# A decoder trunk's scan: the skip term as a diagonal matmul, and two elementwise jobs moved to ScalarE

### What does this kernel compute?

```python
proj = h @ w_in
z, xbc, dt_raw, sc_b, sc_c, sc_h, gate_ssd, gate_sc = _split(proj, ...)
xbc_c = silu(causal_dwconv(xbc, ...) + ssd_conv_b)
xs, bs, cs = _split(xbc_c, [1024, 512, 512])
dt = softplus(dt_raw + ssd_dt_bias)
y, s_new = ssd_scan(xh, dt, a, bs, cs, s_ssm)   # chunks of 128 tokens
y = y + xh * ssd_d[:, None]                     # the skip term
y = y * silu(z)
y = group_rmsnorm(y, ssd_norm, 4)               # 4 groups of 256 channels
y_ssd = y @ w_out_ssd

# in ssd_scan, in each chunk of 128 tokens, 16 heads of 64 channels:
acum = cumsum(dt * a)
decay = exp(where(mask, acum[l] - acum[s], -inf))
y_diag = (C @ B.T * decay) @ (x * dt)
y_off = C @ state_in * exp(acum)
state = exp(acum[-1]) * state_in + (B * exp(acum[-1] - acum)).T @ (x * dt)
```

### What was edited?

In `ssd_chunk`:

- The skip term leaves VectorE. Once per tile eight diagonal matrices `diagD` are made (eight VectorE multiplications of the identity), and in each chunk eight bf16 matmuls of 128x128 add `diag(D) @ x` to `y_ps`. The two VectorE operations L935 and L937 (multiply by D, add `y_ps`) go; the gate's multiplication reads `y_ps` directly.
- `rhs_cum` was one GpSimd operation of 128x512 per group. It is now four ScalarE activations of 128x128 (copy with a scale per partition), 16 per chunk.
- The multiplication by the norm's weight was one VectorE operation of 128x1024 (L949). It is now eight ScalarE activations of 128x128, after those that give `g_rstd`.
- `g_v` goes; `g_rstd` is computed in place.

```diff
@@ -678,6 +678,9 @@
         proj_chunks(w_in, l, C_Z, 8, hT, R_hT, nt, consume_z)
 
         handoff(R_pre, R_rc + R_r2)
+        for j in range(8):
+            P.op("dve", lambda e, j=j: e.tensor_scalar(out=diagD[:, j, :], in0=ident_f, scalar1=vecsT[:, j, V_DP(l):V_DP(l) + 1], scalar2=None, op0=ALU.mult),
+                 reads=[R_const, R_tab], writes=[R_diagD])
         for ci in range(nchunk):
             ssd_chunk(l, k, ci, samp, v)
         if pend_evac:
@@ -857,8 +860,9 @@
             rb = g % 2
             R_ps = pb(rb).rearrange("p (h f) -> p h f", h=4)
             hs = slice(4 * g, 4 * g + 4)
-            P.op("pool", lambda e: e.tensor_tensor(out=rhs_cum[rb][:], in0=U_f[v].unsqueeze(1).to_broadcast([128, 4, 128]),
-                 in1=da_tok[:, hs].unsqueeze(2).to_broadcast([128, 4, 128]), op=ALU.mult), reads=[R_datok, R_const], writes=[R_rc[rb]])
+            for hh in range(4):
+                P.op("act", lambda e, hh=hh: e.activation(out=rhs_cum[rb][:, hh, :], in_=U_f[v], func=AF.Copy, scale=da_tok[:, 4 * g + hh:4 * g + hh + 1]),
+                     reads=[R_datok, R_const], writes=[R_rc[rb]])
             P.op("pool", lambda e: e.tensor_tensor(out=rhs2[rb][:], in0=MB_f[v].unsqueeze(1).to_broadcast([128, 4, 128]),
                  in1=nacum[:, hs].unsqueeze(2).to_broadcast([128, 4, 128]), op=ALU.subtract), reads=[R_nacum, R_const], writes=[R_r2[rb]])
             P.op("pe", lambda e: e.matmul(pb(rb), lhsT=ones_f, rhs=rhs_cum[rb][:].rearrange("p a b -> p (a b)"), start=True, stop=True),
@@ -893,10 +897,13 @@
                 yb = 2 + (j // 4)
                 osl = y_ps[64 * half:64 * half + 64, j, :]
                 last = (not has_state) and (not samp)
-                P.op("pe", lambda e, h=h, hh=hh, osl=osl, last=last: e.matmul(osl, lhsT=xdt_tok[:, h, :], rhs=MT[rb][:, hh, :], start=(not samp), stop=last, skip_group_check=samp),
+                if half == 0:
+                    P.op("pe", lambda e, j=j: e.matmul(y_ps[:, j, :], lhsT=diagD[:, j, :], rhs=xbc_c[:, j, cols], start=(not samp), stop=False, skip_group_check=samp),
+                         reads=[R_diagD, R_xc[j]], writes=[BANK[yb]], inc=False)
+                P.op("pe", lambda e, h=h, hh=hh, osl=osl, last=last: e.matmul(osl, lhsT=xdt_tok[:, h, :], rhs=MT[rb][:, hh, :], start=False, stop=last, skip_group_check=samp),
                      reads=[R_xdt, R_MT[rb]], writes=[BANK[yb]], inc=(hh == 3))
                 if has_state:
-                    P.op("pe", lambda e, h=h, hh=hh, osl=osl: e.matmul(osl, lhsT=sT_bf[:, h, :], rhs=Cp_all[:, h, :], start=False, stop=True),
+                    P.op("pe", lambda e, h=h, hh=hh, osl=osl, half=half: e.matmul(osl, lhsT=sT_bf[:, h, :], rhs=Cp_all[:, h, :], start=False, stop=True),
                          reads=[R_sTbf[g], R_Cp[g]], writes=[BANK[yb]], inc=(hh == 3))
             if not samp:
                 S_ps = pb(7, 256, 256 * (g % 2))
@@ -932,22 +939,20 @@
         stage2b(3)
         if samp:
             ssd_sample_state(l, y_ps)
-        P.op("dve", lambda e: e.tensor_tensor(out=yg[:], in0=xbc_c[:, 0:8, cols], in1=vecsT[:, :, V_DP(l):V_DP(l) + 1].to_broadcast([128, 8, 128]), op=ALU.mult),
-             reads=R_xc[0:8] + [R_tab], writes=[R_yg])
-        P.op("dve", lambda e: e.tensor_tensor(out=yg[:], in0=yg[:], in1=y_ps, op=ALU.add), reads=[R_yg, BANK[2], BANK[3]], writes=[R_yg])
-        P.op("dve", lambda e: e.tensor_tensor(out=yg[:], in0=yg[:], in1=sz[:, :, cols], op=ALU.mult), reads=[R_yg, R_sz], writes=[R_yg])
+        P.op("dve", lambda e: e.tensor_tensor(out=yg[:], in0=y_ps, in1=sz[:, :, cols], op=ALU.mult), reads=[BANK[2], BANK[3], R_sz], writes=[R_yg])
         P.op("act", lambda e: e.activation(out=y_sq[:], in_=yg[:], func=AF.Square), reads=[R_yg], writes=[R_ysq])
         gn_ps = pb(6).rearrange("p (g f) -> p g f", g=4)
         for g in range(4):
             for q in range(2):
                 P.op("pe", lambda e, g=g, q=q: e.matmul(gn_ps[:, g, :], lhsT=ones_b[:], rhs=y_sq[:, 2 * g + q, :], start=(q == 0), stop=(q == 1)),
                      reads=[R_ysq, R_cb], writes=[BANK[6]], inc=(g == 3 and q == 1))
-        P.op("act", lambda e: e.activation(out=g_v[:].rearrange("p a b -> p (a b)"), in_=pb(6), func=AF.Ln, bias=EPS, scale=1.0 / 256),
-             reads=[BANK[6]], writes=[R_gv])
-        P.op("act", lambda e: e.activation(out=g_rstd[:].rearrange("p a b -> p (a b)"), in_=g_v[:].rearrange("p a b -> p (a b)"), func=AF.Exp, scale=-0.5),
-             reads=[R_gv], writes=[R_grstd])
-        P.op("dve", lambda e: e.tensor_tensor(out=yg[:], in0=yg[:], in1=vecsT[:, :, V_SSDN(l):V_SSDN(l) + 1].to_broadcast([128, 8, 128]), op=ALU.mult),
-             reads=[R_yg, R_tab], writes=[R_yg])
+        P.op("act", lambda e: e.activation(out=g_rstd[:].rearrange("p a b -> p (a b)"), in_=pb(6), func=AF.Ln, bias=EPS, scale=1.0 / 256),
+             reads=[BANK[6]], writes=[R_grstd])
+        P.op("act", lambda e: e.activation(out=g_rstd[:].rearrange("p a b -> p (a b)"), in_=g_rstd[:].rearrange("p a b -> p (a b)"), func=AF.Exp, scale=-0.5),
+             reads=[R_grstd], writes=[R_grstd])
+        for j in range(8):
+            P.op("act", lambda e, j=j: e.activation(out=yg[:, j, :], in_=yg[:, j, :], func=AF.Copy, scale=vecsT[:, j, V_SSDN(l):V_SSDN(l) + 1]),
+                 reads=[R_yg, R_tab], writes=[R_yg])
 
         def evac_tail():
             P.op("dve", lambda e: e.tensor_tensor(out=ynT[:, :, cols].rearrange("p (g q) c -> p g q c", q=2), in0=yg[:].rearrange("p (g q) c -> p g q c", q=2),
```

More of the change, by code:

```diff
@@ L328, in build_program @@
     y_sq = A.alloc("y_sq", [128, 8, 128], BF16)
-    g_v = A.alloc("g_v", [128, 4, 128], F32)
+    diagD = A.alloc("diagD", [128, 8, 128], BF16)
     g_rstd = A.alloc("g_rstd", [128, 4, 128], F32)
@@ L348, in build_program @@
     R_MT = [Res("MT0"), Res("MT1")]; R_cd = Res("cd")
-    R_yg = Res("yg"); R_dt1 = R_yg; R_dt2 = R_yg; R_acc = [Res("acc0"), Res("acc1")]; R_ysq = Res("y_sq"); R_gv = Res("g_v"); R_grstd = Res("g_rstd")
+    R_yg = Res("yg"); R_dt1 = R_yg; R_dt2 = R_yg; R_acc = [Res("acc0"), Res("acc1")]; R_ysq = Res("y_sq"); R_gv = Res("g_v"); R_diagD = Res("diagD"); R_grstd = Res("g_rstd")
     R_sT = [Res(f"sT{g}") for g in range(4)]; R_sTbf = [Res(f"sTbf{g}") for g in range(4)]; R_tmpS = Res("tmpS")
@@ L353, in build_program @@
     s0A_sem = P.new_sem("s0A_sem"); s0T_sem = P.new_sem("s0T_sem"); cs_sem = P.new_sem("cs_sem"); cs_sem2 = P.new_sem("cs_sem2")
-    SSD_RES = [R_dtok, R_datok, R_nacum, R_Btok, R_xdt, R_xdtd, R_cbm] + R_rc + R_r2 + R_Eoff + R_Cp + R_E + R_MT + [R_cd,
+    SSD_RES = [R_dtok, R_datok, R_nacum, R_Btok, R_xdt, R_xdtd, R_cbm] + R_rc + R_r2 + R_Eoff + R_Cp + R_E + R_MT + [R_cd, R_diagD,
                R_yg, R_ysq, R_gv, R_grstd] + [R_tmpS, R_s0A, R_s0T, R_Bm, R_daexp, R_cdA, R_csx, R_css]
```

### What did one profiled run look like?

The page is one execution under the profiler, slowest core; times in us unless marked ns, Lnnn a source line. Parts: engine busy times, 40 slices in busy tenths (PEclk is TensorE's granted clock), DMA queues, the critical chain, the costliest instruction groups (busy, mean ns, idle before and its releaser), DMA issues.

```text
span 6081.3 us, 69391 instructions; the slowest of 8 cores (6034.9 to 6081.3 us)
## 1 busy us (share of the span) xinstructions
PE 4246.0 (70%) x22832; PEld 2043.6 (34%) x22832; DVE 2170.3 (36%) x3660; ACT 1528.5 (25%) x2931; POOL 896.1 (15%) x1206
## 2 busy tenths in 40 slices
PE   2897857657485841588889897584757767138988
PEld 1443423223232331344335443232323323134533
DVE  1112154545545442211222213555454544222222
ACT  2102052424224220210222214233241423003032
POOL 0000022131312110000000001313121131010000
PEclk9999977869596865699899999596977868568998
DMA  6454615335061655545333244260715336463434
GB/s 128 77 94 77 104 32 87 67 52 101 14 115 25 104 105 120 103 78 94 63 66 62 53 72 71 35 111 7 125 28 87 66 53 114 109 132 62 73 56 104
DMA packets 195537, 475.61 MB, mean 78 GB/s; under 512 B 15690, under 2 KB 86090, under 8 KB 195086
## 3 DMA queue, kind: packets, MB, share of 16 engines
q0 software_dynamic: 114336, 415.61, 39.7%
q1 hardware_dynamic: 80852, 55.56, 3.0%
HBM read 858.83 MB, written 27.85 MB: 146 GB/s over the span
## 4 chain that ended last, share of the span: by engine, by line
PE 54%; DMA 14%; DVE 13%; ACT 10%; issue 7%; POOL 1%; SPq 1%; DVEq 0%; ACTq 0%; POOLq 0%
PE psum L400 47%; DMA ws<-w_in 5%; DMA ws<-ffn_w_gu 3%; PE psum L864 3%; DVE yg L632 3%; DMA yg<-s0A_in 3%; DMA ssm_s_out<-yg 2%; ACT hT_st L511 2%; DVE MT L874 1%; ACT Eoff L866 1%; POOL rhs_cum L860 1%; PE psum L502 1%; ACT n_sq L500 1%; DVE E_t L867 1%; ACT hT L511 1%
## 5 line engine op out<-in xcount | busy, mean ns | idle before, releaser
L400 PE MATMUL psum<-hT_st,ws 128*128 128x512 bf16 (+1 forms) x7040 | 1362.8, 356 | 96.8 <-DMA ws<-ffn_w_gu 75.7
L400 PE MATMUL psum<-hT,ws 128*128 128x512 bf16 (+3 forms) x5200 | 1087.2, 367 | 361.2 <-DMA ws<-w_in 123.5
L400 PEld LDWEIGHTS psum<-hT_st,ws 128*128 128x128 bf16 x7040 | 639.5, 100 | 810.4 <-issue 190.4
L400 PEld LDWEIGHTS psum<-hT,ws 128*128 128x128 bf16 (+1 forms) x5200 | 488.8, 104 | 936.9 <-issue 520.7
L565 DVE TENSOR_TENSOR hid<-f_sg,psum 128x512 bf16<-128x512 f32 (+1 forms) x440 | 267.1, 608 | 1129.0 <-PE psum L400 1112.4
L400 PE MATMUL psum<-hid,wdq 128*128 128x512 bf16 (+1 forms) x3520 | 651.9, 347 | 0.0
L563 ACT ACTIVATE f_sg<-psum 128x512 f32<-128x512 f32 (+1 forms) x440 | 234.6, 533 | 1195.0 <-PE psum L400 1189.3
L400 PEld LDWEIGHTS psum<-hid,wdq 128*128 128x128 bf16 x3520 | 314.3, 98 | 330.7 <-issue 0.8
L387 POOL DMA_DIRECT2D ws<-w_in x320 | 169.8, 531 | 1381.0 <-PE psum L400 1310.3
L632 DVE SCALAR_TENSOR_TENSOR yg<-xbc_pre,xbcv,yg 128x512 f32<-128x512 f32 (+1 forms) x480 | 317.4, 671 | 129.7 <-ACT xbc_pre L615 51.2
L525 DVE SCALAR_TENSOR_TENSOR xT<-psum,modT,xT 128x512 f32<-128x512 f32 x192 | 144.2, 751 | 600.9 <-PE psum L400 599.0
(11 more groups left out here) (147 smaller groups left out, 4218.2 us busy)
## 6 DMA issues: line engine op xcount, KB each, us to landing
ws<-w_in POOLq DMA_DIRECT2D x320, 512.0 KB, 6.5
ws<-ffn_w_gu POOLq DMA_DIRECT2D x176, 512.0 KB, 7.0
wdq<-ffn_w_down POOLq DMA_DIRECT2D x64, 704.0 KB, 7.6
ws<-w_ada POOLq DMA_DIRECT2D x72, 512.0 KB, 8.6
ws<-w_out_ssd POOLq DMA_DIRECT2D x40, 512.0 KB, 7.6
ws<-w_out_sc POOLq DMA_DIRECT2D x40, 512.0 KB, 7.4
ws<-w_o POOLq DMA_DIRECT2D x40, 512.0 KB, 6.7
yg<-s0A_in SPq DMA_DIRECT2D x32, 512.0 KB, 4.7
```

Of the source, the lines that this page charges most:

```text
L400: e.matmul(o, lhsT=a, rhs=b, start=st, stop=sp),
```

### How fast was the old version?

| | us |
|---|---|
| time, median of 2 runs (6070.68 to 6080.8) | 6075.74 |
| the profiled execution, its own time | 6082.85 |
| its span, slowest core (core 7) | 6081.3 |
| spans of the 8 cores | 6034.9 to 6081.3 |
| busy: TensorE / VectorE / ScalarE / GpSimd | 4246.0 / 2170.3 / 1528.5 / 896.1 |
| three neighbouring windows of one chunk each (1554.5 to 1661.3) | 35.5, 35.7, 35.6 |
| in such a window busy: TensorE / VectorE / ScalarE / GpSimd | 15.8 / 20.4 / 9.4 / 15.0 (means) |
| granted TensorE clock in these windows | 0.50 |

### What did the forecast say?

The prediction took a chain from ScalarE to TensorE to VectorE, with no engine full, to bound each chunk. Its terms, 120 + 16 + 10, came to plus 146 us, for a forecast of 6220 us, range 6150 to 6270.

### Faster or slower?

The kernel now needs 3.2% more time.

The changed kernel is slower: the ratio of its time to that of the kernel before is 1.0325, with a 95% interval of 1.031 to 1.0339.

The account below looks back on a forecast made before the run.

Parts of the forecast that it names:

- The end is set by a chain through the engines; what counts is the place in an engine's order.: Inside a chunk: no engine is full; a chain ScalarE to TensorE to VectorE, group after group, sets the end.
- Price of an activation, estimated at 0.39 us, 0.48 from start to start.: The 24 new ScalarE activations per chunk: 0.39 us each plus 0.09 between dependent ones; nearest profiled row 0.37.
- B_tok delayed by 3.2 us, the last group's first exponential in all by 7.9.: Following chunk: the norm's weight activations delay the B_tok copy 3.2 us; the last group's first exponential comes 7.9 later.
- Two VectorE operations less, 2.7 us per chunk, and the diagonal matmuls plus 0.3.: Chunk: removed operations between last state update and gate save 2.7 us, 90 over 34 chunks; diagonal matmuls add 0.3.
- Net about plus 5 us in the 24 following chunks.: Chunks that follow another in their tile: about 5 us more each, with the 2.7 off; 120 us in the sum.
- Plus 2 in the 8 first ones.: First chunk of each tile: 2 us more each, 16 us in the sum.
- Some 10 us at the tiles' ends.: Tiles' ends: some 10 us more in all.
- The rival, activations under 0.25 us and VectorE sped up by a free GpSimd, 6030 us.: ScalarE and VectorE: activations without gaps, so the 90 us removed outweigh the delay; about 6030 us, no chance of its own.
- The sum: Whole kernel: 120 + 16 + 10, plus 146 us.

### Why was the prediction right in direction and too low in size?

The forecast was 6220 us, between 6150 and 6270; the changed kernel took 6276, where the kernel before takes 6081.

**The main cause.** The four rhs_cum activations of each group of heads were put into ScalarE's queue behind both exponentials of the group before, where GpSimd had made them ahead. That lengthens the stretch from a chunk's copy of B_tok to the last group's first exponential from 19.7 to 24.4 us in each chunk that follows another in its tile. With rhs_cum alone put back on GpSimd the stretch was 20.0 us and the kernel took 6100 to 6118 us (the 0.3 us that the stretch keeps are there with the diagonal matmuls alone, too). With the activations left on ScalarE but issued one group ahead the kernel took 6180 us, and the stretch was 21.5 us: two thirds of the loss in it came back with the order alone. Of the 4.7 us, 2.9 lie between the first two groups, whose exponentials had started 3.3 us apart and now start 6.2 apart; between the second and the third the distance was 6.2 us in either kernel.

**The second cause** is the norm's weight as eight activations of 128x128. They take 3.84 us from start to end in most chunks, and the next chunk's copy of B_tok, which doesn't need them, waits behind them: 7.34 us after the square (y_sq) instead of 4.40. With the weight alone put back on VectorE the kernel took 6182 to 6237 us, median 6192.

**What the change was right in** is the diagonal matmul. Alone, it brought the kernel to 6018 us (one execution), 1% faster than before; the mean span of the eight cores fell from 6049.5 to 5995.0 us. Removing two VectorE operations of 1.22 us saves 2.65 us at the end of a chunk; the diagonal matmuls take 0.36 us of it back in each of three groups, so a chunk gained 1.6 us.

**The steps that failed** are sizes of terms. Forecast and measured: 5 and 5.8 us in each of 24 following chunks, 2 and 4.3 us in each of 8 first chunks, 10 and 28.6 us at the tiles' ends, nothing and 7.8 us for the chunks with the samples. All err to the same side.

Point by point:

- *"The end is set by a chain through the engines; what counts is the place in an engine's order."* Right. ScalarE was busy for only 18.3 us of a chunk's 41.4 (trace after, one chunk) and still set the pace.
- *Price of an activation, estimated at 0.39 us, 0.48 from start to start.* Right: 0.399 us on average over the 544 rhs_cum activations of the trace, and eight in 3.84 us in most chunks. The Trainium skill, "ScalarE: Activation LUTs", section "What ACT_TABLE_LOAD costs", gives 186 ns plus 0.833 ns per element plus about 93 ns for each per-partition pointer; for 128 elements with one pointer that makes an estimate of 386 ns, and the trace agrees to 13 ns.
- *B_tok delayed by 3.2 us, the last group's first exponential in all by 7.9.* Near: on average over the 24 chunks 2.9 and 7.7, and 3.2 and 7.9 in one traced chunk, where the eight activations had an idle 0.39 us between them. The working written out doesn't reach 7.9, though. The delays of 3.2 and 0.9 and three groups of 1.9 + 2.05 + 2.1 us, against 15.86 us before for these three, make 6.4. What it leaves out is in the last interval, where the four activations stand behind the cast of the state (sT_bf) as well: it measured 7.39 us, not 6.05.
- *Two VectorE operations less, 2.7 us per chunk, and the diagonal matmuls plus 0.3.* The first term stood, 2.65. But the last stretch of a chunk, from the last group's first exponential to the square, shrank by only 1.9: the diagonal matmuls cost 0.36 us in each of the last two groups, which with a small rest makes 0.77. This term was too small by more than a factor of two, 0.5 us in each chunk.
- *"Net about plus 5 us in the 24 following chunks."* The terms in the same paragraph, 7.9 less 2.7 plus 0.3, make 5.5, and it was rounded down because "some of that fills waits that were there". As good as nothing was filled: it measured 5.8 (7.7 less 2.65 plus 0.77). That is 24 x 0.8, 19 us of the miss.
- *"Plus 2 in the 8 first ones."* This step was wrong by a factor of two. The prediction doesn't say how it got the 2; it is what is left of 5 without B_tok's delay of 3.2, as if the rest were the same in a first chunk. It measured 4.3 us (34.2 / 8), 18 us more in all. In a first chunk no multiplication into ynT from an earlier chunk runs beside GpSimd: in the kernel before its second rhs_cum took 1.04 us there and 2.02 in a following chunk, so a first chunk had more to lose. Its stretch from B_tok to the last group's first exponential grew by 6.2 us (18.5 to 24.7), not by 4.7.
- *"Some 10 us at the tiles' ends."* This step was wrong by almost a factor of three. It is 28.6 us: the eight activations stand between the exponential and the last multiplication of the branch there too, and the matmuls that follow wait for it. The first matmul on ynT comes 2.25 us later, the first on vT 2.9 us, at ten tile ends. With the weight alone back on VectorE it is 0.2.
- *The rival, activations under 0.25 us and VectorE sped up by a free GpSimd, 6030 us.* Neither was seen: an activation took 0.399 us, and VectorE's multiplication into MT went from a mean of 0.806 to 0.828 us. With both moves undone the time was 6018 us, so a time near 6030 was to be had, but without ScalarE.

The sum was 146 us, and 195 were measured. The two chunk terms and the tile ends make up 19 + 18 + 19 of the miss, and the chunks with the samples, left out of the sum, 7.8. These 64 us are means over the cores, whose spans grew by 215.6 us, 70 more than the sum; the slowest core, which makes the time, grew by 198.4, since it stood 31.8 us above the mean in the trace before and 14.6 in the one after. Why that is so wasn't followed up; the cores differ by 29 to 46 us among themselves in either trace. Of the 56 us between 6220 and 6276, 49 are the sum's; most of the rest is its start, since the time before was taken as 6075.7 from two executions and over more of them it is 6081.

### What carries over to other kernels?

Moving work to an engine that is idle for three quarters of the span costs nothing only if that work stands in its queue where the engine would have idled. Before moving, write down the target engine's queue around each wait: what stands behind the new instruction that doesn't need it, and what the new instruction stands behind. If a pipeline works on two groups, issue the next group's preparation before the present group's dependent steps; here that alone gave back two thirds of the stage's loss. And look at each part of a combined change alone: this one had a gain of 1% in it, hidden under a loss of 4%. Look, too, at where running ahead had really saved time: here that was mostly between the first two of the four groups, where 2.9 of the 4.7 us were lost.

### What did the runs show that had not been expected?

- A 128x128 matmul set between matmuls of 128x64 costs more than its neighbours. In the last group the steps from one matmul to the next are 0.11 to 0.13 us, and 0.24 and 0.22 us into and out of the diagonal one (1597.44, 1597.68, 1597.90). The Trainium skill, "TensorEngine Tiling (Array Packing)", section "Key Properties", says that a change of tiling mode drains TensorE; the trace agrees with a loss at both changes. The kernel before has such a step as well, 0.25 us from its last matmul of 128x64 to the one of 128x128 for the state (1624.34, 1624.59), and the diagonal's weight load took 0.10 us, less than the 0.13 to 0.15 of its neighbours. That speaks for the change of shape and against the weight load; no run here separates the two.
- GpSimd's 128x512 operation took 1.04 us alone and up to 2.02 us beside VectorE's two-input operation on SBUF. Freeing GpSimd did not end this: its remaining operation (rhs) went from a mean of 1.036 to 1.316 us, since it now runs beside the late multiplication into ynT (3.02 us for two where 2.07 would be expected of them alone).
- The numbers of a chunk repeat. The sum over the 24 following chunks differed by at most 0.2% among the 8 cores of one kernel. With the activations one group ahead that held also in an execution whose total time was 2.8% off (6355.6 against 6180.1 us), and the two stretches that this edit leaves alone measured 7.34 and 9.56 us in it, as in the changed kernel. A change in such a stage can be judged from one trace where the total time can't.
